# Order of work in three stages of a two-layer attention block: index units first, gate chunks in pairs, selections ahead of rotations

## The chip, the cores and the metric

One core of one Trainium2 chip runs the whole program. The metric is the device time of one execution in microseconds (us), taken as the median over runs.

## The reference, cut to what matters

The program computes one mixer-plus-feed-forward block and then two identical hybrid attention layers on a sequence of S = 1024 tokens of width 1024. The change touches only the hybrid layers, and in them only the order in which work is issued:

```python
h = x @ w_in                                   # one wide projection, split by column
sq, sk = rope(sq), rope(sk)                    # 4 + 1 heads of 64: sparse attention
iq, ik = rope(iq), rope(ik)                    # 8 + 1 heads of 64: the index
dq, dk = rope(dq), rope(dk)                    # differential attention
idx_score = sum_h w_h * relu(iq_h @ ik.T)      # causal, fp32
idx       = top_k(idx_score, 256)              # per row; the sparse attention's mask
gate      = silu(h_gate)                       # 1024 features
```

Every product is made of three TensorE matmuls, high x high, high x low and low x high, so that fp32 accuracy is kept.

## The kernel before, in words

A layer is a row of stages, each a block at whose end all engines meet. Three of them matter here.

**Product stage** (`product_stage`, "the first half's stage"). Eight units of 128 output features are made one after the other; a unit is 48 matmuls of 512 columns (L347 to L349) into one of four pairs of PSUM banks. Then eight k steps of the wide product follow: 24 matmuls of 332 columns each (`psum<-W,H`). For each item SyncE loads the weights, and GpSimd splits them into a high part (cast, L448) and a low part (subtraction, L450). TensorE waits on `split` before each item, and GpSimd waits for `products` of the item before last. VectorE rotates each unit (L471, L474, L465) with a partner copy that ScalarE's queue moves. Units 0 to 2 are the sparse queries and keys (`SQ`), units 3 to 7 the index queries and keys (`IQ`). The `IQ` results are themselves split into high and low by GpSimd (L454, L456), one unit behind each of the items 7 to 11: the halves of unit n come behind item n + 4.

**Index stage** (`index_stage`). The rows of the score matrix are taken in eight row tiles t of 128 queries; tile t has 128(t + 1) keys. A step is a pair of heads and up to 512 keys: six matmuls with 64 contraction rows each (L1943), two of them side by side on the upper and the lower half of the array. There are 48 steps: four for each of the tiles 0 to 3, and eight for each of the tiles 4 to 7. ScalarE applies the ReLU to each half step out of PSUM (L1960), into one of four slots; VectorE adds it, weighted, to the score tile (L1981 for head 0, L1978 for the others), then takes the row maximum (L1985) and adds the causal mask (L1986). TensorE may be three steps ahead of the ReLU (`bent`), and the ReLU four heads ahead of VectorE (`added`). Between the steps TensorE also makes three units of the gate projection, 16 chunks each; a chunk is three matmuls of 512 columns (L347 to L349). The list `upto` says how many chunks have been issued behind each step: their share follows the keys done so far, from step 3 on. A unit's first chunk waits for its weights' `split` and for the last unit's copy out of PSUM (`staging.copied`), which ScalarE makes (L1880) one step behind the unit's last chunk. A unit's first chunk comes at least two steps behind the last unit's end.

**Search stage** (`search_stage`). TensorE makes 17 units (4 forgetting-attention, 5 gate, 8 rotated) of 48 matmuls in a ring of three PSUM pairs, then eight wide k steps of 512 columns. VectorE first searches thresholds in 32 bisections (L2047, L2050), then rotates the eight units (L2198 cosine part, L2201 sine part, L2187 the partner added) and makes six selections, tiles 2 to 7 (`topk.select`, L2075 to L2085). The sine part writes `tk_rot`, which has one slot: its partner copy (ScalarE's queue, four DMAs) must have landed before the next sine part, and the copy is issued only once the partner before it was added. Rotation n must have read its PSUM pair (`scaled`) before TensorE starts unit n + 12, and, for the wide step's first pass in the order 4, 5, 6, 7, 0, 1, 2, 3, rotation 5 before tile 4, rotation 6 before tile 0 and rotation 7 before tile 2. In the kernel before, selection 2 + n stands behind rotation n.

Of the kernel before, what the change touches and what calls it, by code (L numbers as in the profile page):

```python
# [16 lines left out]
P = 128  # L17
S = 1024
D = 1024
NT = S // P  # L20
# [12 lines left out]
IDX_SCALE = 512 ** -0.5  # L33
TOPK = 256
BISECTIONS = 32
QK_SCALE = 64 ** -0.5
# [160 lines left out]
def twin(nc, stack, name, shape):  # L197

    at = nc.sbuf_base
    plain = sbuf(nc, stack, name, shape)  # L200
    rest = nc.alloc_sbuf_tensor_at(f"{name}_rest", shape, FP32R, offset=at)[(slice(None),) * len(shape)]
    return plain, rest
# [1682 lines left out]
def index_stage(kit, IQ_parts, R, VS, IS, AM, causal, prepare, XT, rest, pipe, staging, GATE, first):  # L1885
# [5 lines left out]
    H, SLOTS, PAIRS, UNIT_PAIR, CHUNKS, U = 8, 4, 3, 3, 2 * KT, GATES_BESIDE  # L1891
    scored, bent, added, done, own_d = (kit.sem(f"ix_{n}") for n in ("scored", "bent", "added", "done", "own_d"))
    steps = [(t, h, c) for t in range(NT) for h in range(0, H, 2) for c in range(0, P * (t + 1), HALF)]
    end_of = lambda t, c: min(P * (t + 1), c + HALF)
# [1 line left out]
    bent_by = [2 * max(s for s, (tt, hh, _) in enumerate(steps) if (tt, hh) == (t, h - h % 2)) + h % 2 + 1  # L1896
               for t, h in heads]
    share = [end_of(t, c) - c for t, h, c in steps]
    whole = sum(share) * 6 // 5
    upto, last_step, n = [], [], 0  # L1900
    for s in range(len(steps)):
        while n < (CHUNKS * U if s == len(steps) - 1 else CHUNKS * U * sum(share[:s + 1]) // whole):
            if n and n % CHUNKS == 0 and s < last_step[-1] + 2:
                break
            n += 1
            if n % CHUNKS == 0:
                last_step.append(s)
        upto.append(n)
    with nc.Block() as block:
        @block.sync  # L1910
        def _(sp):
# [176 lines left out]
def search_stage(kit, XT, rest, pipe, topk, staging, halves, fox, GATE, FQD, rope, DQD, DV):  # L2088
# [10 lines left out]
    U = COPIED + ROPES  # L2099
# [5 lines left out]
    with ExitStack() as mem:  # L2105
# [4 lines left out]
        with nc.Block() as block:  # L2110
            @block.sync
            def _(sp):
                sp.dma_start(table, rope).then_inc(rope_in, 16)
                for i in range(DONE + pipe.DEPTH, len(pipe.items)):
                    pipe.load(sp, i)
# [63 lines left out]
            @block.vector  # L2179
            def _(dve):  # L2180
                topk.search(dve)
                own = Own(dve, dve_own)

                def add_partner(n):
                    dve.wait_ge(swapped[n % TURNS], 64 * (n // TURNS + 1))
                    dst = turned[n % RING]
                    dve.tensor_tensor(dst, dst, partner[:, n % TURNS, :], ALU.add).then_inc(added, 1)  # L2187

                for n in range(2):
                    dve.wait_ge(staging.kept[n], 16 * len(range(n, DONE + COPIED, 2)))  # L2190
                dve.wait_ge(rope_in, 16)
                for n in range(ROPES):
                    dve.wait_ge(products, DONE + COPIED + n + 1)
                    out = kit.pair((COPIED + n) % n_pairs)
                    scale = QK_SCALE if n < ROPES // 2 else 1.0
                    if n >= RING:
                        dve.wait_ge(put[n % RING], 16 * (n // RING))
                    own(dve.scalar_tensor_tensor(turned[n % RING], out, scale, cos, ALU.mult, ALU.mult))  # L2198
                    if n >= TURNS:
                        dve.wait_ge(swapped[n % TURNS], 64 * (n // TURNS))  # L2200
                    dve.scalar_tensor_tensor(rot[:, n % TURNS, :], out, scale, sin, ALU.mult, ALU.mult  # L2201
                                             ).then_inc(scaled, 1)
                    own.wait()
                    if n:
                        add_partner(n - 1)
                    if n < NT - TOPK // P:
                        topk.select(dve, TOPK // P + n)
                add_partner(ROPES - 1)


def pair_scores(pe, at, qs, ks, n, more):
# [713 lines left out]
def rows_of(w, c, e):  # L2925

    return [(w[k * P:(k + 1) * P, c:e], e - c) for k in range(KT)]


def layer(kit, l, XD, XT, REST, DQ, C, LAM, OM, GATE, FQD, DQD, half_size, d):  # L2930
# [4 lines left out]
    w_feat, w_tok = d["w2_feat"][l], d["w2_tok"][l]  # L2935
# [7 lines left out]
    SQ, SQ_rest = twin(nc, early, "SQ", [P, 3, S])  # L2943
# [12 lines left out]
    IQ, IQ_rest = twin(nc, index, "IQ", [P, 5, S])  # L2956
    more = sbuf(nc, index, "IQ_high", [P, 2, S], FP32R)
    IQ_high = [SQ_high[:, m, :] for m in range(3)] + [more[:, m, :] for m in range(2)]
    items = [(w_feat[m], S) for m in range(8)]
    items += rows_of(w_tok, 0, 332)  # L2960
    dst = [SQ[:, j, :] for j in range(3)] + [IQ[:, j, :] for j in range(5)]
    ropes = [(dst[m], QK_SCALE if m < 2 else IDX_SCALE if 3 <= m < 7 else 1.0) for m in range(8)]
    wide = Wide(332, lambda act, bank, t: act.activation(VS[:, t, :], bank, ACT.Copy))

    product_stage(kit, "pa", XT, REST, items, ropes, rope, place=slots_of(0, 6), W1=W1, W2=W2, partner=slots_of(6, 8),
                  rot=MB[:, 0:4 * S].bitcast(FP32).rearrange("p (a n) -> p a n", a=2),
                  halves={3 + m: (IQ[:, m, :], IQ_high[m], IQ_rest[:, m, :]) for m in range(5)}, wide=wide)
    IS = flat[:, 0:KEYS]
    room = flat[:, KEYS:]
    staging = Staging(kit, [room[:, n * S:(n + 1) * S] for n in range(2)])  # L2970
    items = [(w_feat[12 + m], S) for m in range(KT - GATES_BESIDE, KT)]
# [4 lines left out]
    spare = MB[:, 0:4 * S].bitcast(FP32).rearrange("p (a n) -> p a n", a=2)  # L2976
    R = [spare[:, n, :] for n in range(2)] + [own[:, n, :] for n in range(2)]
    index_stage(kit, (IQ_high, [IQ_rest[:, m, :] for m in range(5)]), R, VS, IS, AM, causal, prepare, XT, REST, pipe, staging, GATE, KT - GATES_BESIDE)
    index.close()
    DV = ends.enter_context(nc.sbuf_tensor("DV", [P, NT, 512], FP32, side="right"))[:, :, :]  # L2980
    with ExitStack() as mem:
        topk = TopK(kit, mem, IS, AM, MB, room[:, 3 * S:3 * S + S // 2].bitcast(BF16), room[:, 2 * S:3 * S], causal)
# [53 lines left out]
def second_block(kit, residual, XD, XT, REST, half_size, C, d):  # L3036

    nc = kit.nc
    with ExitStack() as mem:
        LAM = sbuf(nc, mem, "LAM", [P, 2])  # L3040
        OM = sbuf(nc, mem, "OM2", [P, 2, NT * HALF])
        GATE, FQD, DQD = (nc.dram_tensor(n, (P, m, S), FP32).ap() for n, m in (("GATE", KT), ("FQD", 4), ("DQD", 8)))
        DQ = nc.alloc_sbuf_tensor_at("DQ", [P, 8, S], FP32, offset=kit.free_at)[:, :, :]
        residual.close()
        kit.clear_semaphores()
        with nc.Fori(0, DEPTH_2) as l:
            layer(kit, l, XD, XT, REST, DQ, C, LAM, OM, GATE, FQD, DQD, half_size, d)
            kit.clear_semaphores()
# [85 lines left out]
```

## Time and profile before

| | |
|---|---|
| median of 3 runs | 3093.64 us |
| the runs | 3089.48, 3093.64, 3093.92 us |
| the profiled execution's own time | 3088.53 us |
| its span | 3086.9 us |
| TensorE busy | 2853.1 us, 92% of the span |
| VectorE, ScalarE, GpSimd busy | 53%, 32%, 27% |
| mean granted TensorE clock | 0.961 of 2.4 GHz |

The profiled execution spends 1.6 us outside its span. TensorE is busy nearly all the time, so what can be won lies in its idle stretches, in matmuls that run at the lower clock level, and in matmuls that start later than they need to behind the one before. A matmul's duration (0.39 us for 512 columns) overlaps its neighbours; the distance from one start to the next, 0.227 us, is its price.

### The profile page before, as it was taken

To read this page: it belongs to the slowest core of one execution; us is meant where nothing else is said; L and a number is where in the kernel's file an instruction comes from. 1 tells how busy PE (TensorE), PEld (TensorE's weight loads), DVE (VectorE), ACT (ScalarE), POOL (GpSimd) and SP (SyncE) were. 2 spreads that over 40 slices of the span, in tenths; PEclk is the share of its full clock that TensorE was granted. 3 is DMA by queue.
4 is the path that set the end of the run, shared out by engine and by line. 5 is a ranking of instruction groups with operands and counts; after the bars stand their busy time and mean duration, and the time that the engine had idled before them with its cause. 6 is when DMAs were issued, how large, how long until landed. Compare 5 with 4: busy or idle time off the path is not lost. (4 is left out here: it accounts for less than half of the span.)

```text
span 3086.9 us, 39679 instructions
## 1 busy us (share of the span) xinstructions
PE 2853.1 (92%) x15108; PEld 2329.0 (75%) x15108; DVE 1637.0 (53%) x2808; ACT 978.8 (32%) x1969; POOL 826.3 (27%) x536
## 2 busy tenths in 40 slices
PE   5999888989999999989899989988898999899988
PEld 4777687778888888868678778876686688688767
DVE  4170476533224224233589835685434799365856
ACT  3150454121001001110467034564103571244741
POOL 1232103213333333415133333003134232312021
PEclk9999898999999999999899999999899999999989
DMA  3101002111121121132122420004321123400032
GB/s 114 35 31 52 1 1 86 62 35 43 40 68 39 38 69 48 41 134 55 43 82 89 136 104 1 2 1 168 133 64 43 66 99 113 143 1 1 1 136 96
DMA packets 83150, 194.12 MB, mean 63 GB/s; under 512 B 15488, under 2 KB 34448, under 8 KB 81936
## 3 DMA queue, kind: packets, MB, share of 16 engines
q1 hardware_dynamic: 71056, 153.78, 14.8%
q10 hardware_dynamic: 11904, 37.76, 4.0%
q8 instruction: 125, 2.05, 0.3%
q14 instruction: 65, 0.53, 0.1%
HBM read 141.18 MB, written 33.55 MB: 57 GB/s over the span
## 5 line engine op out<-in xcount | busy, mean ns | idle before, releaser
L347 PE MATMUL psum<-H,W 128*128 128x512 f32 x896 | 360.7, 403 | 27.6 <-POOL W L1865 11.5
L348 PE MATMUL psum<-H,W 128*128 128x512 f32 x896 | 352.1, 393 | 0.0
L349 PE MATMUL psum<-H,W 128*128 128x512 f32 x896 | 351.5, 392 | 0.0
L347 PE MATMUL psum<-H,ffn_W 128*128 128x512 f32 x672 | 262.9, 391 | 4.8 <-DVEq L1715 3.1
L349 PE MATMUL psum<-H,ffn_W 128*128 128x512 f32 x672 | 262.4, 390 | 0.0
L348 PE MATMUL psum<-H,ffn_W 128*128 128x512 f32 x672 | 262.4, 390 | 0.0
L347 PEld LDWEIGHTS psum<-H,W 128*128 128x128 f32 x896 | 169.7, 189 | 84.7 <-issue 29.0
L349 PEld LDWEIGHTS psum<-H,W 128*128 128x128 f32 x896 | 170.0, 190 | 36.2
L348 PEld LDWEIGHTS psum<-H,W 128*128 128x128 f32 x896 | 170.2, 190 | 32.5 <-issue 0.2
L1482 POOL CAST ffn_W<-ffn_W 128x1024 fp32r<-128x1024 f32 (+1 forms) x77 | 65.2, 846 | 471.2 <-PE psum L349 469.3
L2050 DVE TENSOR_SCALAR_CACHE_REDUCE MB<-OM,tk_mid 128x512 bf16<-128x512 f32 (+2 forms) x192 | 184.3, 1010 | 2.3
L2018 ACT ACTIVATE MB<-OM,tk_mid 128x384 bf16<-128x384 f32 (+2 forms) x192 | 157.2, 820 | 67.1 <-DVE tk_mid L2047 67.1
L1863 POOL CAST W<-W 128x1024 fp32r<-128x1024 f32 (+1 forms) x56 | 53.9, 962 | 454.1 <-PE psum L349 433.7
L1696 DVE TENSOR_SCALAR ffn_Y<-ffn_G,ffn_par 128x1024 f32<-128x1024 f32 x21 | 21.1, 1004 | 288.6 <-ACT ffn_G L1669 288.6
L1669 ACT ACTIVATE ffn_G<-psum 128x1024 f32<-128x1024 f32 x21 | 21.6, 1031 | 445.6 <-PE psum L349 445.6
L1484 POOL TENSOR_TENSOR ffn_W<-ffn_W,ffn_W 128x1024 fp32r<-128x1024 f32 (+1 forms) x77 | 152.8, 1985 | 6.2
L347 PEld LDWEIGHTS psum<-H,ffn_W 128*128 128x128 f32 x672 | 126.8, 189 | 32.4 <-POOLq L1555 3.5
L349 PEld LDWEIGHTS psum<-H,ffn_W 128*128 128x128 f32 x672 | 126.7, 189 | 26.5
L348 PEld LDWEIGHTS psum<-H,ffn_W 128*128 128x128 f32 x672 | 126.9, 189 | 26.1
L347 PE MATMUL psum<-ffn_W,ffn_PR 128*128 128x512 f32 x336 | 131.2, 390 | 0.0
L349 PE MATMUL psum<-ffn_W,ffn_PR 128*128 128x512 f32 x336 | 130.8, 389 | 0.0
L1865 POOL TENSOR_TENSOR W<-W 128x1024 fp32r<-128x1024 f32 (+1 forms) x56 | 120.4, 2150 | 4.5
(446 smaller groups left out, 6737.5 us busy)
## 6 DMA issues: line engine op xcount, KB each, us to landing
W<-in_w_feat SPq DMA_DIRECT2D x40, 512.0 KB, 3.5
ffn_W<-in_ffn_w_gate SPq DMA_DIRECT2D x21, 512.0 KB, 3.5
ffn_W<-in_ffn_w_val SPq DMA_DIRECT2D x21, 512.0 KB, 3.6
ffn_W<-in_ffn_w_down SPq DMA_DIRECT2D x42, 256.0 KB, 2.6
OM<-in_w_feat SPq DMA_DIRECT2D x16, 512.0 KB, 7.8
OM<-MB ACTq DMA_DIRECT2D x64, 128.0 KB, 2.4
GATE<-OM ACTq DMA_DIRECT2D x16, 512.0 KB, 2.6
tk_partner<-tk_rot ACTq DMA_DIRECT2D x64, 128.0 KB, 2.4
```

The lines of the kernel that those rows point to most:

```text
L347: pe.matmul(out, a1, b1, start=start, stop=False)
L348: pe.matmul(out, a1, b2, start=False, stop=False)
L349: return pe.matmul(out, a2, b1, start=False, stop=stop)
L1482: pool.tensor_copy(w1, w).then_inc(self.rounded, 1)
L1484: pool.tensor_tensor(w2, w, w1.bitcast(FP32), ALU.subtract).then_inc(self.split, 1)
L1669: act.activation(G[:, j % 2, 2:2 + S], kit.pair(j % 2), ACT.Copy).then_inc(gate_out, 1)
L1696: own.then(dve.tensor_scalar(y, x[:, 2:2 + S], par[:, 2, j:j + 1], par[:, 3, j:j + 1], ALU.mult, ALU.add))
L1863: pool.tensor_copy(w1, w).then_inc(self.rounded, 1)
L1865: pool.tensor_tensor(w2, w, w1.bitcast(FP32), ALU.subtract).then_inc(self.split, 1)
L2018: last = act.activation(self.MB[:, self.keys(t)], self.IS[:, self.keys(t)], ACT.Sign, scale=-1.0, bias=self.mid[:, 3 + n:4 + n], accum_out ...
L2050: own(dve.tensor_scalar(MB[:, self.keys(t)], IS[:, self.keys(t)], mid[:, n:n + 1], 0.0, ALU.is_lt, ALU.add, accum_out=self.cnt[:, n:n + 1]))
```

## The change

Three edits, all of order. No instruction is added or taken away on TensorE, VectorE, GpSimd or in the DMA queues.

1. In the product stage the five index units become units 0 to 4 and the three sparse ones units 5 to 7. Their halves thus stand behind the items 4 to 8 and no longer behind 7 to 11.
2. In the index stage no chunk stands in row tiles 0 and 1; chunks come in even numbers, and only behind a whole head pair (all keys of it), from tile 2 on. In tiles 2 and 3 that is behind every second pair. At least four steps lie between a unit's end and the next one's first chunk. The share factor is 11/10 where it was 6/5.
3. In the search stage selection 2 + n stands ahead of rotation n for n = 0 to 4, and the last selection (tile 7) stands behind all rotations.

```diff
     share = [end_of(t, c) - c for t, h, c in steps]
-    whole = sum(share) * 6 // 5
+    share = [w if t >= 2 else 0 for w, (t, h, c) in zip(share, steps)]
+    whole = sum(share) * 11 // 10
     upto, last_step, n = [], [], 0
-    for s in range(len(steps)):
-        while n < (CHUNKS * U if s == len(steps) - 1 else CHUNKS * U * sum(share[:s + 1]) // whole):
-            if n and n % CHUNKS == 0 and s < last_step[-1] + 2:
-                break
+    for s, (t, h, c) in enumerate(steps):
+        goal = CHUNKS * U if s == len(steps) - 1 else CHUNKS * U * sum(share[:s + 1]) // whole // 2 * 2
+        behind = end_of(t, c) == P * (t + 1) and (t >= 4 or h % 4 == 2)
+        while behind and n < goal and not (n and n % CHUNKS == 0 and s < last_step[-1] + 4):
             n += 1
             if n % CHUNKS == 0:
                 last_step.append(s)
         upto.append(n)
+    assert n == CHUNKS * U
...
                 for n in range(ROPES):
+                    if n < NT - 1 - TOPK // P:
+                        topk.select(dve, TOPK // P + n)
                     dve.wait_ge(products, DONE + COPIED + n + 1)
...
                     if n:
                         add_partner(n - 1)
-                    if n < NT - TOPK // P:
-                        topk.select(dve, TOPK // P + n)
                 add_partner(ROPES - 1)
+                topk.select(dve, NT - 1)
...
-    items = [(w_feat[m], S) for m in range(8)]
+    items = [(w_feat[m], S) for m in (3, 4, 5, 6, 7, 0, 1, 2)]
     items += rows_of(w_tok, 0, 332)
-    dst = [SQ[:, j, :] for j in range(3)] + [IQ[:, j, :] for j in range(5)]
-    ropes = [(dst[m], QK_SCALE if m < 2 else IDX_SCALE if 3 <= m < 7 else 1.0) for m in range(8)]
+    ropes = [(IQ[:, m, :], IDX_SCALE if m < 4 else 1.0) for m in range(5)]
+    ropes += [(SQ[:, m, :], QK_SCALE if m < 2 else 1.0) for m in range(3)]
...
-                  halves={3 + m: (IQ[:, m, :], IQ_high[m], IQ_rest[:, m, :]) for m in range(5)}, wide=wide)
+                  halves={m: (IQ[:, m, :], IQ_high[m], IQ_rest[:, m, :]) for m in range(5)}, wide=wide)
```

GpSimd in the product stage, from the weights of the second wide step on (`W` are weight parts, `IQ_rest` and the `_high` tiles the halves of an index unit). Before:

```order
L448 CAST W<-OM 128x332
L450 TENSOR_TENSOR W<-OM,W 128x332
L454 CAST SQ_high<-IQ 128x1024
L456 TENSOR_TENSOR IQ_rest<-IQ,SQ_high 128x1024
L448 CAST W<-OM 128x332
L450 TENSOR_TENSOR W<-OM,W 128x332
L454 CAST IQ_high<-IQ 128x1024
L456 TENSOR_TENSOR IQ_rest<-IQ,IQ_high 128x1024
```

and with the change, where the first two rows are the weights of the first wide step:

```order
L448 CAST W<-OM 128x332
L450 TENSOR_TENSOR W<-OM,W 128x332
L454 CAST IQ_high<-IQ 128x1024
L456 TENSOR_TENSOR IQ_rest<-IQ,IQ_high 128x1024
L448 CAST W<-OM 128x332
L450 TENSOR_TENSOR W<-OM,W 128x332
L448 CAST W<-OM 128x332
L450 TENSOR_TENSOR W<-OM,W 128x332
```

The last halves now stand behind the first wide step's weights, and the other seven wide steps' weights follow each other.

TensorE in the index stage, row tile 3 (`IQ_high`, `SQ_high`, `IQ_rest` are the halves of the index queries and keys, `H,W` a gate chunk). Before:

```order
L1943 MATMUL psum<-IQ_high,SQ_high 128x512 x2
L1943 MATMUL psum<-IQ_rest,SQ_high 128x512 x2
L1943 MATMUL psum<-IQ_high,IQ_rest 128x512 x2
L347 MATMUL psum<-H,W 128x512
L348 MATMUL psum<-H,W 128x512
L349 MATMUL psum<-H,W 128x512
```

With the change, the first two head pairs of the tile and the start of what stands behind them:

```order
L1945 MATMUL psum<-IQ_high,SQ_high 128x512 x2
L1945 MATMUL psum<-IQ_rest,SQ_high 128x512 x2
L1945 MATMUL psum<-IQ_high,IQ_rest 128x512 x2
L1945 MATMUL psum<-IQ_high,SQ_high 128x512 x2
L1945 MATMUL psum<-IQ_rest,SQ_high 128x512 x2
L1945 MATMUL psum<-IQ_high,IQ_rest 128x512 x2
L347 MATMUL psum<-H,W 128x512
L348 MATMUL psum<-H,W 128x512
L349 MATMUL psum<-H,W 128x512
L347 MATMUL psum<-H,W 128x512
L348 MATMUL psum<-H,W 128x512
L349 MATMUL psum<-H,W 128x512
```

Steps now follow each other without a chunk between, and chunks stand together; the number of steps with chunks behind them falls from 36 to 17 (from row tile 3 on: from 30 to 16). By the end of row tile 2, 6 chunks were issued before and 2 are with the change.

VectorE in the search stage, at its end (`tk_rot` and `tk_partner` belong to the rotations, `MB,tk_last` begins a selection). Before:

```order
L2198 SCALAR_TENSOR_TENSOR tk_third<-psum,tk_table 128x1024
L2201 SCALAR_TENSOR_TENSOR tk_rot<-psum,tk_table 128x1024
L2187 TENSOR_TENSOR OM<-OM,tk_partner 128x1024
L2075 TENSOR_SCALAR MB,tk_last<-OM,tk_hi 128x1024
...
L2085 TENSOR_SCALAR MB<-MB 128x1024
L2198 SCALAR_TENSOR_TENSOR OM<-psum,tk_table 128x1024
L2201 SCALAR_TENSOR_TENSOR tk_rot<-psum,tk_table 128x1024
```

With the change:

```order
L2202 SCALAR_TENSOR_TENSOR OM<-psum,tk_table 128x1024
L2205 SCALAR_TENSOR_TENSOR tk_rot<-psum,tk_table 128x1024
L2189 TENSOR_TENSOR tk_third<-tk_third,tk_partner 128x1024
L2202 SCALAR_TENSOR_TENSOR OM<-psum,tk_table 128x1024
L2205 SCALAR_TENSOR_TENSOR tk_rot<-psum,tk_table 128x1024
L2189 TENSOR_TENSOR OM<-OM,tk_partner 128x1024 x2
L2077 TENSOR_SCALAR MB,tk_last<-OM,tk_hi 128x1024
```

The selection of tile 7 has gone behind the last rotation, and the rotations 5, 6 and 7 follow each other.

## Rows read from the trace of the kernel before

**Rows 1.** Timeline, TensorE, product stage: start, us, engine, line, operation [idle before <- releaser].

```profile
1446.29 0.31 PE L347 MATMUL psum<-W,H 128*128 128x332 f32 x1
...
1459.59 0.42 PE L347 MATMUL psum<-W,H 128*128 128x332 f32 x1 [1.91 <-POOL W L450]
...
1464.42 0.42 PE L347 MATMUL psum<-W,H 128*128 128x332 f32 x1 [0.94 <-POOL W L450]
...
1478.81 0.31 PE L349 MATMUL psum<-W,H 128*128 128x332 f32 x1
...
2331.01 0.42 PE L347 MATMUL psum<-W,H 128*128 128x332 f32 x1 [1.92 <-POOL W L450]
```

**Rows 2.** Timeline, GpSimd, product stage, halves ahead of the fourth wide step's weights.

```profile
1453.67 2.04 POOL L454 CAST IQ_high<-IQ 128x1024 fp32r<-128x1024 f32 x1
1455.79 2.38 POOL L456 TENSOR_TENSOR IQ_rest<-IQ,IQ_high 128x1024 fp32r<-128x1024 f32 x1
```

**Rows 3.** First layer's index stage: us, busy PE, PEld, DVE, ACT, POOL, clock, DMA, GB/s.

```profile
1479.60:1572.49 92.89, 79.03 (x432) 48.76 (x433) 65.21 (x80) 45.96 (x100) 17.81 (x10) 0.90 0.14 48
```

**Rows 4.** Waits in the first layer's index stage: us, times, longest; then TensorE's timeline.

```profile
PE psum L347 <- ACT OM L1880: 3.7, 2, 2.2
...
1487.43 0.79 PE L347 MATMUL psum<-H,W 128*128 128x512 f32 x1 [5.93 <-POOL W L1865]
...
1519.53 0.77 PE L347 MATMUL psum<-H,W 128*128 128x512 f32 x1 [2.21 <-ACT OM L1880]
...
2390.45 0.47 PE L347 MATMUL psum<-H,W 128*128 128x512 f32 x1 [2.21 <-ACT OM L1880]
```

**Rows 5.** Timeline, TensorE, index stage: row tile 3 onwards, and the last chunks.

```profile
1499.29 0.50 PE L1943 MATMUL psum<-IQ_high,SQ_high 64*128 64x512 f32 x2
...
1505.37 0.50 PE L1943 MATMUL psum<-IQ_high 64*128 64x512 f32 x2
...
1507.15 0.50 PE L1943 MATMUL psum<-IQ_high,SQ_high 64*128 64x512 f32 x2
...
1562.25 0.40 PE L347 MATMUL psum<-H,W 128*128 128x512 f32 x1
...
1568.16 0.39 PE L349 MATMUL psum<-H,W 128*128 128x512 f32 x1
```

**Rows 6.** Timeline, VectorE, index stage, row tiles 0 to 3.

```profile
1485.43 2.10 DVE L1986 TENSOR_TENSOR OM<-OM,CONST 128x128 f32<-128x128 f32 x1
1490.47 0.60 DVE L1981 TENSOR_SCALAR OM<-MB,VS 128x256 f32<-128x256 f32 x1 [2.94 <-ACT MB L1960]
...
1496.14 0.41 DVE L1981 TENSOR_SCALAR OM<-MB,VS 128x384 f32<-128x384 f32 x1
...
1502.44 0.48 DVE L1981 TENSOR_SCALAR OM<-MB,VS 128x512 f32<-128x512 f32 x1
```

**Rows 7.** Timeline, TensorE, search stage: first wide step, both layers.

```profile
1759.83 0.39 PE L347 MATMUL psum<-W,H 128*128 128x512 f32 x1
...
1768.92 0.79 PE L347 MATMUL psum<-W,H 128*128 128x512 f32 x1 [4.85 <-DVE tk_rot L2201]
...
1772.00 0.39 PE L348 MATMUL psum<-W,H 128*128 128x512 f32 x1
...
2638.01 0.79 PE L347 MATMUL psum<-W,H 128*128 128x512 f32 x1 [5.06 <-DVE tk_rot L2201]
```

**Rows 8.** Timeline, VectorE, search stage: rotation 0, rotation 5, and the last turns.

```profile
1695.01 1.22 DVE L2198 SCALAR_TENSOR_TENSOR OM<-psum,tk_table 128x1024 f32<-128x1024 f32 x1
...
1704.83 1.22 DVE L2201 SCALAR_TENSOR_TENSOR tk_rot<-psum,tk_table 128x1024 f32<-128x1024 f32 x1 [2.41 <-DMA tk_partner<-tk_rot]
...
1748.13 1.23 DVE L2198 SCALAR_TENSOR_TENSOR tk_third<-psum,tk_table 128x1024 f32<-128x1024 f32 x1
...
1762.06 1.22 DVE L2187 TENSOR_TENSOR tk_third<-tk_third,tk_partner 128x1024 f32<-128x1024 f32 x1
...
1767.64 1.23 DVE L2201 SCALAR_TENSOR_TENSOR tk_rot<-psum,tk_table 128x1024 f32<-128x1024 f32 x1 [3.23 <-DMA tk_partner<-tk_rot]
```

## The prediction

> **What bounds the kernel now.** TensorE is busy 92% of the span, so I read its timeline by stage and looked for three things: rows with idle time in brackets, rows whose duration says the lower clock level, and starts farther apart than the columns need. Then I read the timeline of whoever the bracket names. All three edits aim at such places, and each place exists once in each of the two layers.
>
> In the product stage TensorE waits for GpSimd's weight parts in the wide steps, 1.91 and 0.94 us in the first layer and 1.92 us in the second [rows 1]. GpSimd is late because it makes an index unit's halves, 2.04 + 2.38 us, ahead of the next weights [rows 2], while a wide step takes 3.6 us. In the index stage the window has TensorE busy 79.0 of 92.9 us at a granted clock of 0.90, and VectorE 65.2 us [rows 3]: VectorE alone can't set that length. TensorE waits 5.93 us for the first gate weights and 3.7 us in two pieces for ScalarE's copy of a finished gate unit [rows 4]. In the search stage TensorE stands 4.85 and 5.06 us in the first wide step, behind the sine part of the last rotation [rows 7], which is itself late since selection 7 stood ahead of it and the partner copies take their turn one by one [rows 8].
>
> **Edit 1, the product stage.** The wide steps ran from 1446.29 to 1478.81 plus one start distance, 32.7 us. From 1464.42 on nothing is waited for: 95 starts in 14.39 us, 0.1515 us each, so 192 matmuls need 29.1 us [rows 1]. The loss is 3.6 us. With the change the halves stand behind items 4 to 8. A full-width item's weights take the same two operations as the halves, so both together are at most 2 x 4.4 = 8.8 us of GpSimd [rows 2], and a unit of 48 matmuls at 0.227 us (below) gives 10.9 us for them: they hide. The last halves end in unit 7's time; the wide weights, 332 of 1024 columns, then take some 1.4 us per 3.6 us step. VectorE's and the partner DMAs' work is the same in another order of destinations, and the matmuls read PSUM pairs in the same ring. I take 3.6 us for both layers (the second shows one wait of 1.92 us, but matmuls behind it at the low level): **-7.2 us**, bounds -5 and -8.
>
> **Edit 2, the index stage.** First the price of going from a step to a chunk and back. From 1505.37 to 1507.15 there are one step and one chunk, 1.78 us, six start distances [rows 5]. The last 27 chunk matmuls are 5.91 / 26 = 0.227 us apart [rows 5], so six of them would be 1.37 us: a round trip costs 0.41 us.
>
> From tile 3's first step to the last chunk TensorE took 1568.16 - 1499.29 = 68.9 us [rows 5]. With the change that stretch has 14 round trips fewer (30 to 16), 5.7 us; no waits for the copies, 3.7 us, since four steps stand between a unit's end and the next; no fall of the clock behind the first such wait in layer 1, where the matmul is 0.77 us instead of the 0.47 of layer 2 [rows 4]. I price that fall at 2.3 us: half of the 4.7 us or so that matmuls ran at 1.2 GHz. It has four chunks more, 4 x 0.68 = 2.7 us. So 68.9 - 5.7 - 3.7 - 2.3 + 2.7 = 59.9 us.
>
> Ahead of tile 3 the wait of 5.93 us for the weights goes, but the stretch is short of TensorE work and VectorE paces it. VectorE began tile 3 at 1502.44; tile 2 took it 6.3 us (1496.14 to 1502.44). It loses its wait of 2.94 us ahead of tile 1, and, being busy throughout, meets the second weight part's split on GpSimd too. Its row of 2.10 us for a mask addition that does 128 columns [rows 6] is what meeting the first one cost. So 1502.4 - 2.9 + 2 = 1501.5. Without chunks TensorE's lead over VectorE grows from 3.2 us to some 4.5 us, so tile 3's first step starts near 1497 against 1499.3: -2.3 us, bounds -6 and +1. Against it, TensorE is at 1.2 GHz when the dense part begins, as it was at 1487.43 [rows 4], but now behind this mark: +2.3 us, bounds 0 and +4.
>
> The Trainium skill, "SBUF — State Buffer", section "Who interferes with whom", says that VectorE and GpSimd share a port pair as an exclusive lock, the later one blocking for the other's whole instruction. By that each GpSimd subtraction could cost VectorE its full length, and then the start of tile 3 would come about 0.4 us later for each part than I take from the row. The row's 2.10 us lies near that reading, and the sum stays with the row.
>
> Behind the last chunk ScalarE's copy, GpSimd's last part and the stage's end stay as they are, and TensorE restarts cold as before. Layer 1: -9.0 - 2.3 + 2.3 = -9.0 us. Layer 2 had no fall of the clock to lose: -6.7 us. Together **-15.7 us**, bounds -24 and -6.
>
> **Edit 3, the search stage.** The first wide step would reach tile 2, its 19th matmul, at 1759.83 + 18 x 0.227 = 1763.9, and reached it at 1768.92: 5.0 us. Behind it the matmuls ran at the low level: seven starts took 3.08 us, to 1772.00, instead of 1.59 [rows 7]. Cost 6.5 us; the second layer's row shows the same level and 5.06 us, and I take the same.
>
> With the change VectorE does selections 2 to 6 and rotations 0 to 4 in the time they took before, 1695.01 to 1748.13. The partner copy that it waited for behind rotation 0, 2.41 us [rows 8], now lands under selection 3; selection 2, now first, meets GpSimd's weight part (2 us). So rotation 5 starts near 1747.7. Now the selections no longer cover the partner copies. One takes 1767.64 - 1763.28 = 4.4 us from the end of the addition (1762.06 + 1.22) to the next sine part [rows 8], and each turn is that plus a sine part and an addition, 1.2 us each, 6.8 us. Three turns less the last addition are 19 us: rotation 7 is read at 1766.7, against 1763.9 wanted. A wait of 2.7 us stays, bounds 0 and 6. The other deadlines hold: rotation 4 is due one unit ahead of the wide step, at 1748.9, and is read near 1746.5; rotation 0 is due five units ahead, at 1705.4, and is read by 1703.4 (1695.0, 3.9 for selection 2, 2 for meeting GpSimd, 2.4 for itself). Selection 7 ends long before the stage, whose wide steps take eight times 5.4 us. Gain 6.5 - 2.7 = 3.8 us per layer: **-7.6 us**, bounds -13 and 0.
>
> **Sum.** -7.2 - 15.7 - 7.6 = -30.5 us against the profiled execution's 3088.5 us: 3058.0. The median of the runs is 5.1 us above that execution, one run of three within 1 us of it. The same offset would make 3063.1; I go between and say **3060 us**.
>
> **The rivals.**
> - *VectorE or ScalarE paces the dense part.* For: VectorE's 65.2 us of work, begun near 1481, end at 1546 without one wait [rows 3], and the forecast has TensorE end near 1557; groups of four to six chunks starve ScalarE for 3 to 4 us each. Against: four slots and three pairs cover that. The round trips saved become waits: 2 x 5.7 us back, 3071.
> - *The last rotation comes as late as before.* For: the exposed partner copies. Each turn longer by 1 us moves it 3 us. All of edit 3 goes: 3068. Together with the first: 3079.
> - *Better than forecast.* No rest of a wait in the search stage (-5.4) and no cold start behind tile 3 (-4.6): 3050.
> - *Slower.* Ahead of the first chunk TensorE runs eleven steps with small waits for ReLUs in between. If it falls to 1.2 GHz there, and steps and chunks with small waits don't bring it back, tiles 3 to 5 run at the low level: some 26 us of matmuls in each layer take twice as long, 3060 + 52 = 3112. It decides from 15 us per layer on. For: the low level followed the waits of about 5 us [rows 4, 7] and even one of 2.2 us [rows 4]. Against: the window's mean granted clock was 0.90 [rows 3] with waits of 9.6 us in it, and the level came back in about 5 us. The Trainium skill, "TensorE: Matmul & The Clock Gate", section "A second HAM failure mode: psum-queue depth-cycling", tells of a kernel whose short idle times between matmul groups made the clock go back and forth; by that rule this is what would happen here.
>
> That the change does something else than it says is excluded by the order of instructions.
>
> **How the numbers follow.** Forecast 0.58; VectorE or ScalarE paces 0.15; last rotation late 0.09; both 0.02; better 0.12; slower 0.04. Leaving out the last 0.04, the case of both, and the edges of the others gives 3045 to 3074. A change of under 0.2%, 6 us, could hardly be told from none here. All cases but the slow one are beyond it on the fast side; bad sums of two rivals may land inside: faster 0.95, same 0.02, slower 0.03.
>
> **What would show it.** Right: no bracket on the wide 332-column matmuls; the stretch from tile 3's first step to the last chunk near 60 us with no wait on L1880 for TensorE; the first wide step of the search stage with a wait of 2 to 3 us. Wrong: brackets on L1943 or its weight loads that name ReLUs and add up to over 5 us behind tile 3; a granted clock below 0.9 in the index stage; a wait of 5 us on the last rotation.

## The result, and the profile after

The change is a gain of half a percent, and half of what was forecast. The times are medians of one set of runs, both kernels on the same chip.

| | before | with the change |
|---|---|---|
| median | 3089.48 us | 3072.88 us |
| lowest, highest of 5 | 3087.14, 3093.92 | 3070.31, 3075.63 |
| ratio, 95% interval | | 0.9943 [0.9928, 0.9957] |
| the profiled execution's own time | 3088.53 us | 3071.22 us |

The forecast was 3060 us and 3045 to 3074. The time lies inside, near the upper end; in this set the gain is 17 us where about 30 were forecast. The stages say which edit fell short. Each stage is measured from its first matmul to the next stage's first matmul, in the profiled execution of each kernel (the product stage from the first matmul of its first unit on; ten matmuls on a constant, L341, stand ahead of it and are not counted):

| stage | layer 1, before and after | | layer 2, before and after | |
|---|---|---|---|---|
| product | 120.79, 116.95 | -3.8 | 121.43, 117.24 | -4.2 |
| index | 92.59, 84.40 | -8.2 | 89.04, 83.62 | -5.4 |
| search | 238.49, 241.66 | **+3.2** | 240.01, 241.38 | **+1.4** |

Edits 1 and 2 gave 21.6 us by these rows. Edit 3 was to give 7.6 and took 4.5. The rest of the program, whose order is the same, is 1.7 us shorter ahead of the first product stage, 0.4 us shorter behind the first search stage and 1.8 us longer behind the second. Together that makes the 17.3 us between the two profiled executions.

The index window of the changed kernel answers to [rows 3]; the columns are those told there:

```profile
1474.40:1558.80 84.40, 71.80 (x432) 50.91 (x433) 67.00 (x80) 45.01 (x100) 18.35 (x10) 0.92 0.17 52
```

VectorE has 67.0 us of work in 84.4 us. The timeline of TensorE, with the idle time in brackets and its releaser, shows what replaced the waits of [rows 4]:

```profile
1484.00 0.69 PE L1945 MATMUL psum<-IQ_high,SQ_high 64*128 64x384 f32 x2 [3.75 <-ACT MB L1962]
...
1487.12 0.69 PE L1945 MATMUL psum<-IQ_high,SQ_high 64*128 64x384 f32 x2 [1.79 <-ACT ix_R L1962]
...
1517.77 0.47 PE L347 MATMUL psum<-H,W 128*128 128x512 f32 x1 [1.81 <-ACT OM L1880]
```

The wait of 5.93 us for the first weights is gone; 5.5 us of waits for ReLUs stand in its place, in the sparse tiles. Of the two waits for a copy, 2.21 and 1.48 us before, one is left. No wide 332-column matmul of the product stage has a bracket any more, against 1.91 and 0.94 us in [rows 1].

In the search stage TensorE's last rotated unit and its first wide step, which answers to [rows 7]:

```profile
1735.41 0.47 PE L347 MATMUL psum<-H,W 128*128 128x512 f32 x1 [0.92 <-DVE tk_rot L2205]
...
1750.19 0.50 PE L347 MATMUL psum<-W,H 128*128 128x512 f32 x1 [0.93 <-DVE tk_rot L2205]
...
1756.92 0.79 PE L347 MATMUL psum<-W,H 128*128 128x512 f32 x1 [5.07 <-DVE tk_rot L2205]
```

The wait for the last rotation is as long as before, 5.07 us. Two more stand ahead of it: 0.93 us for rotation 6, and 0.92 us for rotation 4 at the start of the last rotated unit. In the second layer the three are 0.22, 1.19 and 5.02 us, where the kernel before had 1.06 and 5.06. VectorE's side of it, which answers to [rows 8]:

```profile
1736.32 1.22 DVE L2202 SCALAR_TENSOR_TENSOR tk_third<-psum,tk_table 128x1024 f32<-128x1024 f32 x1
...
1742.21 1.23 DVE L2205 SCALAR_TENSOR_TENSOR tk_rot<-psum,tk_table 128x1024 f32<-128x1024 f32 x1 [4.67 <-DMA tk_partner<-tk_rot]
...
1748.91 1.23 DVE L2205 SCALAR_TENSOR_TENSOR tk_rot<-psum,tk_table 128x1024 f32<-128x1024 f32 x1 [3.21 <-DMA tk_partner<-tk_rot]
...
1755.64 1.22 DVE L2205 SCALAR_TENSOR_TENSOR tk_rot<-psum,tk_table 128x1024 f32<-128x1024 f32 x1 [3.23 <-DMA tk_partner<-tk_rot]
```

Rotation 5 starts at 1736.32, which is 177.5 us into its stage; before it was 1748.13, 175.6 us into it. The three sine parts of rotations 5, 6 and 7 then each wait for a partner copy.

### The profile page after: what moved, and what is told of

Same layout as the page of the kernel before. It is cut to its first block and busy times, and to the rows that moved or that the text cites. A ratio compares the mean times of both kernels' runs of the same rounds, so it can differ in the third digit from the quotient of the medians.

```text
span 3069.6 us, 39683 instructions
## 1 busy us (share of the span) xinstructions
PE 2836.9 (92%) x15108; PEld 2330.8 (76%) x15108; DVE 1654.4 (54%) x2808; ACT 976.6 (32%) x1969; POOL 837.5 (27%) x536
## 5 line engine op out<-in xcount | busy, mean ns | idle before, releaser
L1669 ACT ACTIVATE ffn_G<-psum 128x1024 f32<-128x1024 f32 x21 | 21.6, 1028 | 445.6 <-PE psum L349 445.6
L1865 POOL TENSOR_TENSOR W<-W 128x1024 fp32r<-128x1024 f32 (+1 forms) x56 | 127.5, 2277 | 4.5
```

The lines of the kernel that those rows point to most:

```text
L1669: act.activation(G[:, j % 2, 2:2 + S], kit.pair(j % 2), ACT.Copy).then_inc(gate_out, 1)
L1865: pool.tensor_tensor(w2, w, w1.bitcast(FP32), ALU.subtract).then_inc(self.split, 1)
```

## The experiments

All runs of a set share their runs of the kernel before on the same chip: 3088.50 us in the first set, 3089.73 in the second, 3092.09 in the third. Ratios are compared rather than times across sets. The edits below are shown against the changed kernel.

### Taking edit 3 away, and trying it alone

The first kernel puts each selection back behind its rotation and keeps the rest:

```diff
-                    if n < NT - 1 - TOPK // P:
-                        topk.select(dve, TOPK // P + n)
                     dve.wait_ge(products, DONE + COPIED + n + 1)
...
                         add_partner(n - 1)
+                    if n < NT - TOPK // P:
+                        topk.select(dve, TOPK // P + n)
                 add_partner(ROPES - 1)
-                topk.select(dve, NT - 1)
```

> Edits 1 and 2 without edit 3: each selection stands behind its rotation, as before. Theory A (edit 3 gives nothing, because the partner copies of the last three rotations are now exposed and the last sine part comes as late as before): the search stage takes 238 to 240 us per layer as before the change, and the kernel is as fast as the whole change or 1 to 5 us faster, 3068 to 3073 us. Theory B (edit 3 gives the 3.8 us per layer that was forecast, and the shortfall lies in the index stage): 7 us slower than the whole change, near 3080 us.

Measured: 3066.58 us, ratio 0.9920 [0.9902, 0.9938]. The search stages take 239.4 and 239.2 us, 2.3 and 2.2 less than with the whole change: theory A. The intervals of the two kernels' ratios overlap a little, so that edit 3 costs something on top of edits 1 and 2 rests on the stages. The second kernel is the one before with edit 3 only, the same diff the other way.

> Edit 3 alone on the kernel before. Theory A: no gain, 3089 to 3094 us, with a wait of about 5 us on the last rotation in the first wide step and some 5.7 us from the addition behind rotation 4 to the next sine part. Theory B: 3082 us, and that wait is 2.7 us or shorter.

Measured: 3091.61 us, ratio 1.0008 [0.9998, 1.0017], search stages of 241.2 and 241.6 us, with waits of 5.08 and 5.03 us for the last rotation. Theory A again. So edit 3 gives nothing, with the other edits or without them.

### Other orders of the same selections

Both keep edits 1 and 2. The first moves only selection 7 behind the last rotation, the others follow their rotations as before; the second takes selections 2 to 5 ahead of rotations 0 to 3, and moves 6 and 7 to the end:

```diff
-                    if n < NT - 1 - TOPK // P:
+                    if n < NT - 2 - TOPK // P:
                         topk.select(dve, TOPK // P + n)
...
                 add_partner(ROPES - 1)
+                topk.select(dve, NT - 2)
                 topk.select(dve, NT - 1)
```

> Edits 1 and 2, selections 2 to 6 behind rotations 0 to 4 as before, only selection 7 behind the last rotation. Theory A: selection 6 now covers the partner copy of rotation 4, so one turn fewer is exposed: the last sine part comes some 4 us earlier than with the whole change, the wait in the first wide step is 0 to 2 us, and the kernel takes 3061 to 3066 us. Theory B (the last rotation is late because VectorE has too much work ahead of it in either order): the same time as the whole change, within 2 us.

Measured: 3055.34 us, ratio 0.9883 [0.9866, 0.9900]; search stages 236.3 and 233.1 us. That is theory A's way, at a time 6 us below the lowest it gave. The wait for the last rotation is 3.33 us in the first layer, where the last partner copy took 5.8 us, and 0.66 in the second, where it took 4.4.

> Edits 1 and 2, selections 2 to 5 ahead of rotations 0 to 3, selections 6 and 7 both behind the last rotation. Theory A: rotation 4 comes some 9 us earlier and the three exposed turns of 6.8 us begin earlier by as much, until the last unit itself sets the time: the wait on the last rotation is 0 to 1 us and the clock does not fall there; 3058 to 3064 us. Rival: selections 6 and 7 behind the rotations take VectorE some 20 us beside the wide steps' weight parts on GpSimd, whose parts then come late: waits on W L1865 in the wide steps and no gain, over 3068 us.

Measured: 3052.85 us, ratio 0.9880 [0.9864, 0.9895]; search stages 232.1 and 233.0 us. Theory A's mechanism, at a time 5 us below the lowest it gave; the rival did not come. In this kernel VectorE's last turns read:

```profile
1730.20 1.23 DVE L2205 SCALAR_TENSOR_TENSOR tk_rot<-psum,tk_table 128x1024 f32<-128x1024 f32 x1 [3.34 <-DMA tk_partner<-tk_rot]
...
1750.37 1.22 DVE L2205 SCALAR_TENSOR_TENSOR tk_rot<-psum,tk_table 128x1024 f32<-128x1024 f32 x1 [2.18 <-DMA tk_partner<-tk_rot]
```

and TensorE's wait for the last of them:

```profile
1751.64 0.50 PE L347 MATMUL psum<-W,H 128*128 128x512 f32 x1 [0.64 <-DVE tk_rot L2205]
```

The last sine part has been read 191.3 us into the stage (1750.37 + 1.22 - 1560.31). With the whole change it is 198.1, before 196.4, with one selection moved 193.9. TensorE's first wide step starts at 186.5 here and wants it 18 start distances of 0.227 us on, at 190.5, so 0.64 us is all that is left to wait, and no matmul behind it is at the low level. In the second layer it is 0.63 us.

The two orders sort edit 3's halves. Selection 7 behind everything is the good half: alone on top of edits 1 and 2 it takes 3.2 and 6.0 us off the search stages. Selections ahead of their rotations is the bad half: it puts selection 6 ahead of rotation 4, and no selection then covers rotation 4's copy, which rotation 5's sine part waits for. Two exposed copies become three. Moving selection 6, 8.8 us of VectorE, to the end as well brings a further exposed copy. The trade pays in the first layer alone (232.1 against 236.3 us, where the kernel with one selection moved had its long copy) and not in the second (233.0 against 233.1), and the two ratios are the same. So moving selection 7 is shown to be worth its place; what moving selection 6 too is worth is not.

The last of this group is the kernel before with that order alone.

> The kernel before with one edit, in the search stage: selections 2 to 5 ahead of the rotations 0 to 3, selections 6 and 7 behind the last rotation. Theory A (what costs in edit 3 is that rotation 5 starts late and two more partner copies lie open behind it; with two selections out of the way VectorE reaches the last rotation early enough): no wait of TensorE on the last sine part in the wide steps, 6 us less in the first layer and 7 in the second, as in the run with edits 1 and 2, 13 us together, ratio about 0.9958. Theory B (the gain there came with edits 1 and 2): 5 us less or smaller, ratio 0.998 or above.

Measured: ratio 0.9956 [0.9940, 0.9971]; search stages 232.3 and 232.6 us, 6.2 and 7.4 less than before; waits of 0.69 and 1.01 us are left. Theory A: the gain stands without edits 1 and 2.

### Edits 1 and 2 by themselves

> Edit 1 without the other two. Theory A (the three edits act in their own stages and add up): the product stage shortens by the 3.8 and 5.5 us that the stages of the changed kernel show, 9.3 us together, ratio about 0.997 to the kernel before; the index and search stages keep their lengths within 1 us. Theory B (a good part of the shorter index stage is edit 1's, since GpSimd comes to it with less behind it): the index stage is shorter by 3 us or more per layer too, ratio 0.995 or below, and TensorE's wait of 5.93 us for the first gate weights is then clearly shorter.

Measured: ratio 0.9978 [0.9969, 0.9987], product stages 117.0 and 117.2 us (-3.8, -4.2), index stages 93.1 and 92.2. The 5.5 us of the expectation had counted the constants' matmuls ahead of the second layer's stage, which took 5.7 us in the changed kernel and 7.0 before; by the measure of the table above it is 4.2, as here. The index stages did not get shorter, so theory B is out.

> Edit 2 without the other two. Theory A (the edits add up): 8.2 and 5.4 us less in the two index stages, 13.6 us together, ratio about 0.9956; the waits of 1.91 and 0.94 us in the wide steps of the product stage stay as in the kernel before. Theory B (edit 2 needs edit 1): under 9 us, ratio 0.997 or above.

Measured: ratio 0.9953 [0.9939, 0.9966], product stages 121.2 and 121.4, index stages 84.1 and 83.7 us. Of the two waits in the first layer's wide steps only the first, 1.93 us, shows here, with the stage no shorter for it. Theory A; the parts add up: 6.8 and 14.5 us by the ratios are 21.3, and both edits together gave 24.7 by theirs. The first edit alone also shows that the second layer's index stage in the profile of before was a lucky one: 89.0 us in the profile of before, but 92.2, 93.1 and 91.6 us in the three other kernels that have that order. There, as in layer 1, some matmuls of the stretch from tile 3 on are at the low level (mean granted clock of the stretch 0.95, 0.95 and 0.98); the profile of before had none (1.00).

### What a change from a step to a chunk costs

Edits 1 and 2, with chunks placed singly behind any step from tile 2 on:

```diff
-        goal = CHUNKS * U if s == len(steps) - 1 else CHUNKS * U * sum(share[:s + 1]) // whole // 2 * 2
-        behind = end_of(t, c) == P * (t + 1) and (t >= 4 or h % 4 == 2)
+        goal = CHUNKS * U if s == len(steps) - 1 else CHUNKS * U * sum(share[:s + 1]) // whole
+        behind = True
```

> Edits 1 and 2 without edit 3, but chunks stand singly behind any step from row tile 2 on, not in pairs behind whole head pairs: 28 steps with chunks behind them where the pairs have 16 (from tile 3 on 25 and 15). It is to be read against the run with edits 1 and 2 alone, which took 3066.6 us. Theory A (each change from a step to a chunk and back costs TensorE 0.41 us): from tile 3 to the last chunk 10 x 0.41 = 4.1 us more per layer, 12 x 0.41 = 4.9 us per stage, less up to 1 us for chunks that fill the start: 3074 to 3076 us, ratio about 0.995. Theory B (that part of the stage is paced by VectorE or ScalarE, and the round trips are hidden): within 2 us of 3066.6 us, ratio about 0.992, with the idle time of TensorE behind ScalarE's ReLUs smaller by as much as the round trips cost.

Measured: 3070.39 us, ratio 0.9938 [0.9924, 0.9951]; index stages 86.9 and 87.1 us against 84.7 and 84.3 with pairs. Between the two theories, so I split the stretch from tile 3's first step to the last chunk, layer 1, into what the columns need at 0.227 us per 512, what the starts lie farther apart at full clock, the waits in brackets (each with some 0.2 us that it adds beside the bracket), and the rest at the low level:

| | stretch | columns | farther apart | waits | low level |
|---|---|---|---|---|---|
| before | 68.9 | 48.8 | 13.0 | 4.0 | 3.0 |
| the change | 62.0 | 51.5 | 8.1 | 2.0 | 0.4 |
| edits 1 and 2, pairs | 63.2 | 51.5 | 8.2 | 2.0 | 1.5 |
| edits 1 and 2, singles | 64.2 | 50.8 | 11.4 | 1.6 | 0.4 |

Ten round trips more cost 3.2 us, 0.32 us each: theory A's mechanism at three quarters of its price. What made the whole stretch only 1.0 us longer is one chunk less in it and a shorter stay at the low level. The rows show where the price is paid; from the run with pairs:

```profile
1506.47 0.39 PE L349 MATMUL psum<-H,W 128*128 128x512 f32 x1
1506.78 0.50 PE L1945 MATMUL psum<-IQ_high,SQ_high 64*128 64x512 f32 x2
1507.12 0.40 PE L1945 MATMUL psum<-IQ_rest,SQ_high 64*128 64x512 f32 x2
1507.36 0.39 PE L1945 MATMUL psum<-IQ_high,IQ_rest 64*128 64x512 f32 x2
```

From the chunk's last matmul to the step's first it is 0.31 us, from that to the next 0.34, and then 0.24 again: 0.2 us. From a step to a chunk it is the same, 0.33 and 0.34 us in the mean of 20 such places before. No bracket tells of it.

### Chunks earlier, and farther apart

The share of the keys counted from tile 0, so that the first pair comes behind the sixth step and not the twelfth:

```diff
-    share = [w if t >= 2 else 0 for w, (t, h, c) in zip(share, steps)]
```

> Edits 1 and 2 without edit 3, but the share of the keys is counted from row tile 0 on, so that the first pair of chunks stands behind the sixth step and not behind the twelfth: 17 steps with chunks behind them where there are 16. It tells what the late first chunk is worth; to be read against 3066.6 us. Theory A (it is worth the wait of 5.9 us for the first gate weights, but the stage's start is short of work for TensorE anyway): the wait on L1865 comes back with 2 to 5 us per layer, the waits for ReLUs of 1.12 and 4.76 us go, and the time stays within 4 us of 3066.6 us. Theory B (the late first chunk carries much of edit 2's gain): 6 us or more longer, 3073 us or above, ratio 0.994 or above.

Measured: 3059.87 us, ratio 0.9909 [0.9895, 0.9923]; index stages 81.1 and 82.1 us, 3.6 and 2.1 less. Neither theory had it faster. The wait for the first weights is back, 4.84 and 4.71 us, and the change's late start was worth less than nothing: four chunks more by the end of tile 2, 2.7 us of columns, put tile 3's start only 0.6 and 0.1 us back, since TensorE waits for ReLUs there when it has no chunks. With selections 6 and 7 last:

> Edits 1 and 2, the share of the keys counted from row tile 0 on, and selections 6 and 7 behind the last rotation. Theory A (the stages add up): 3052.9 us of the run with the selections so, less the 5.7 us by which the index stages of the run with early pairs were shorter, 3047 us, ratio 0.986. Theory B (the 6.7 us between the medians of the runs with early and with late pairs were scatter of the runs): 3053 us, ratio 0.988.

Measured: 3050.00 us, ratio 0.9870 [0.9851, 0.9889], the fastest kernel of the study, halfway between the theories by its time; all stages as in the runs that it is made of (index 81.1 and 82.0, search 232.2 and 232.4). Its interval overlaps that of the late pairs with the same selections, 0.9880 [0.9864, 0.9895]; that early pairs gain over late ones, as theory A has it, rests on the stages' lengths, in two kernels and both layers.

At least six steps between units instead of four:

```diff
-        while behind and n < goal and not (n and n % CHUNKS == 0 and s < last_step[-1] + 4):
+        while behind and n < goal and not (n and n % CHUNKS == 0 and s < last_step[-1] + 6):
```

> As the run before it, but at least six steps between a unit's end and the next one's first chunk where four were. Theory A (TensorE's wait of 1.81 us for ScalarE's copy at that place, which four steps left in both layers, is covered by two steps more): the wait goes, one chunk step fewer, 2 us less per layer, 3043 us if the other takes 3047. Theory B (the steps that now follow each other wait for ReLUs, since ScalarE is busy with the copy): the idle time moves to L1944, the same time within 2 us.

Measured: 3056.86 us, ratio 0.9887 [0.9868, 0.9905]; index stages 85.2 and 84.3 us, 4.1 and 2.3 longer. The idle time moved as theory B said, and the stages grew by more than it said. TensorE and ScalarE at that place:

```profile
1515.09 0.50 PE L1944 MATMUL psum<-IQ_high,SQ_high 64*128 64x512 f32 x2 [2.64 <-ACT ix_R L1961]
```

```profile
1511.78 1.28 ACT L1880 ACT_TABLE_LOAD   x1
1513.08 1.02 ACT L1880 ACTIVATE OM<-psum 128x1024 f32<-128x1024 f32 x1
```

The copy, which applies the gate's silu, holds ScalarE for 2.3 us, 1.28 of them a table load ahead of it, and no ReLU runs in that time. TensorE may be three steps ahead of the ReLU, so more steps ahead of the chunk only change the wait's name, from 1.81 us for L1880 to 2.64 for a ReLU; a second wait of 1.50 us appears at the other unit's end, where the copy takes 1.0 us and has no table load ahead of it.

## Why the prediction was right in part

**Edit 1: right.** 7.2 us forecast; 3.8 and 4.2 us in the profile, the same alone, 6.8 us by the ratio of the edit alone. The wide matmuls have no bracket, as said.

**Edit 2: right in size, partly by luck.** 15.7 us forecast; 13.6 in the profile, 14.5 by the ratio alone. The luck is in layer 1: of the forecast's terms two fell short by 2.5 us together, and a third, a loss of 2.3, did not come.
- The stretch of layer 1 from tile 3 on went from 68.9 to 62.0 us, forecast 59.9. The columns grew by the 2.7 us of the sum. The round trips gave 4.9 us where 5.7 were forecast. (The steps with chunks are 16, 15 of them from tile 3 on; the text ahead counts 17 and 16. By the right count the term would be 6.2 us, so a round trip gave 0.33 us and not 0.41.) With the 2.3 us of a cold start that the sum set behind tile 3's first step the forecast was 62.2. That start did not come: the low level costs 0.4 us in the whole stretch, where before it cost 3.0, a gain of 2.6 where the sum had 2.3 gained and 2.3 lost.
- The waits for copies gave 2.0 us where the sum had 3.7. The step that failed is "since four steps stand between a unit's end and the next". Four steps take TensorE some 3 us, and at the first unit's end ScalarE's part is a ReLU, a table load and the copy. There the wait went from 2.21 us to 1.81 only. At the second unit's end, where no table is loaded, the 1.48 us went, as forecast. The profile of before has the table load, 1.28 us at 1517.06, and the sum left it out.
- Tile 3 starts 1.3 us earlier in its stage (1492.5 - 1474.4 = 18.1, before 19.4), forecast 2.3. The waits for ReLUs in tile 2 were not in the sum.

**Edit 3: wrong, and nearly the whole miss.** A gain of 3.8 us per layer was forecast; the layers lost 3.2 and 1.4. The rival of the last rotation as late as before, which had 9 in 100, came true, and its price of 8 us is two thirds of the miss. That the time still lies inside the range is in part luck: the range's upper end had edit 3 at no gain, not at a loss. The forecast had rotation 7 read at 1766.7, 194.2 us into the stage; it was read at 198.1. Two steps failed.
- *"Rotation 5 starts near 1747.7"*, 175.2 us into the stage. It started at 177.5. The wait of 2.41 us for a copy went, as forecast. But the sum added 2 us for one meeting with GpSimd's weight part and left all others as they were. VectorE's operations ahead of rotation 5 were longer by 8.6 us in all than the same operations elsewhere in these traces before, and by 13.0 with the change, 4.4 more. Of these, 2.6 lie at the search's end or in selection 2. The last steps of the threshold search met the weight part. The same six-element operations in the run without edit 3 and in the changed kernel, first VectorE of the former:

```profile
1682.62 0.17 DVE L2059 TENSOR_SCALAR tk_mid<-tk_lo 128x6 f32<-128x6 f32 x1
...
1683.03 0.23 DVE L2061 TENSOR_SCALAR tk_hi<-tk_lo,tk_steps 128x6 f32<-128x6 f32 x1
```

then VectorE and GpSimd of the latter:

```profile
1680.38 0.91 DVE L2059 TENSOR_SCALAR tk_mid<-tk_lo 128x6 f32<-128x6 f32 x1
...
1681.53 2.29 DVE L2061 TENSOR_SCALAR tk_hi<-tk_lo,tk_steps 128x6 f32<-128x6 f32 x1
```

```profile
1680.23 1.04 POOL L1863 CAST W<-W 128x1024 fp32r<-128x1024 f32 x1 [7.32 <-PE psum L349]
1681.35 2.44 POOL L1865 TENSOR_TENSOR W<-W 128x1024 fp32r<-128x1024 f32 x1
```

  The other 1.8 us lie in selections 3, 4 and 5. Before, each (with the addition ahead of it) was longer by 2.0 to 2.2 us, nearly all of it beside GpSimd's subtraction; with the change each is longer by 2.7, since the cast ahead of the subtraction meets it too. Selection 5's scan, before, when the meeting fell on the operation ahead of it (3.20 us), and with the change, when that operation met the cast (1.60 us where it takes 1.01 alone) and the scan the subtraction:

```profile
1732.08 1.76 DVE L2080 TENSOR_TENSOR_SCAN OM<-tk_one,OM 128x768 f32<-128x768 bf16 x1
```

```profile
1714.75 3.87 DVE L2082 TENSOR_TENSOR_SCAN OM<-tk_one,OM 128x768 f32<-128x768 bf16 x1
```

  The meeting at the search's end is not edit 3's doing, and not what makes rotation 5 late: the search ends 122.5 us into the stage or 125.3 to 125.6, in either order of the selections (before, 122.5 in layer 1 and 125.5 in layer 2; with the change, 125.3 and 122.5). In the changed kernel's second layer it ends at 122.5, selection 2 meets the weight part in its place, and rotation 5 starts at 177.8 all the same, 0.9 us later than before.
- *"One takes 4.4 us"*. The copies behind rotations 5 and 6 took 4.4 us, the first one, behind rotation 4, 5.8 (1736.40, the addition's end, to 1742.21), with 0.26 MB of weights moving beside it; in the second layer it took 6.0.

With 2.3 and 1.4 us more the wait of 2.7 us becomes 6.4; TensorE's two waits in the wide step are 6.0. Nor did *"The other deadlines hold"* come true: rotation 4 was to be read 174.0 us into the stage and was read at 176.5, which is the wait of 0.92 us at the last rotated unit. The rest of what was lost is the low level, which the sum had taken as won: 14 matmuls of the wide steps ran at it, where 7 did in [rows 7]; in the second layer it was 10 in both kernels.

Behind both stands a margin that was read too kindly. From rotation 5's start to the last sine part's end VectorE took 20.7 us before (1748.13 to 1768.87) and takes 20.5 now (1736.32 to 1756.86): the 7.5 us of selection 7 went, and waits of 4.67 and 3.21 us for copies came. The sum had this at 19.0, a gain of 1.7 us, and rotation 5's start at a gain of 0.4. The two steps that failed cost 2.3 and 1.4 us, 3.7 together against this margin of 2.1.

**The other rivals.** VectorE or ScalarE did not pace the dense part: behind tile 3 no step of the changed kernel has a bracket that names a ReLU. With six steps between units ScalarE did so in two places. The clock did not stay low: its mean over the first layer's index stage rose from 0.90 to 0.92. Over the second layer's it fell from 0.96 to 0.93, but there 0.96 was the lucky one; three other kernels with the old order had 0.90 to 0.93 there.

**Not seen: the better order.** TensorE's deadlines name rotations and no selection. With selections 6 and 7 behind the last rotation the stage ends within 0.6 to 1.0 us of what TensorE allows.

## What to carry to other kernels

When a late result holds the bottleneck, count what stands ahead of it on its engine, and move all that no one waits for behind it; and then look which transfers lose the work that covered them: here the first gave up to 6 us per layer and the second took it back. A margin of two microseconds on an engine that loses 2 to 3 us each time it meets GpSimd's weight part is no margin: when its work is moved, price anew every such meeting, and not only the first. And when waits are taken away from a matmul stream by putting work further apart, look at what the engine that releases it does in that time, its table loads included.

## What the hardware did that I had not expected

- A VectorE operation on 128 x 6 elements took 2.29 us beside a GpSimd subtraction of 2.44 us, and 0.23 us without it; in the kernel with edit 3 alone it took 2.48 us. A scan of 128 x 768 lost the same 2.1 us (3.87 against 1.76). So the price is about that of GpSimd's operation at either size. The Trainium skill, "SBUF — State Buffer", section "Who interferes with whom", calls the shared port pair an exclusive lock; by these rows the trace agrees, more plainly than the row of 2.10 us in [rows 6], by which the sum had gone.
- The change between 64-row pairs and 128-row matmuls costs 0.2 us in each direction, none of it as idle time in the profile. [rows 5] had it at 0.41 for both; in a whole stretch ten round trips cost 3.2 us. Where the difference goes is not shown.
- The partner copy of 4 x 128 KB took 4.3 to 4.8 us in most exposed turns behind rotation 3 and later, and 5.6 to 6.1 us in ten, in seven of the kernels. In eight of the ten a weight load of 0.26 MB was issued 1.2 to 1.9 us behind the first of the four copies, while the four were being issued; in no turn of 4.3 to 4.8 us was one issued in that time (they were issued 1.0 us ahead of it or earlier, or 2.8 us behind it or later). In the other two no weight load is near. No run moved the weight load, so that it makes the copy long is not shown, and the other two stay open.
- ScalarE's table load of 1.28 us stands ahead of the first gate copy (a silu) of each layer's index stage and of no later one, 2 loads for 24 copies, in all kernels of the study; neither the ReLUs between the copies nor the return to silu brings another. The copy begins at its end (1511.78 + 1.28, 1513.08). The Trainium skill, "ScalarE: Activation LUTs", section "What ACT_TABLE_LOAD costs", gives 1283 ns for the load, which the trace shows to the hundredth, and about 1380 ns of drain with it, of which this row shows nothing.
